# Second block's layer norms: first halves of the next two strips beside the last tile, and three rotating PSUM banks

## The diff under test

The memory attention's norm takes the banks of its products and turns in rotation from 5, 6 and 7. In three norms the next projection's first two strips are computed in two halves of 256 tokens: the first half of strip 0 is issued before the last tile's turn, that of strip 1 behind it, and the other halves after the norm, in banks 0 and 1. The three norms are the memory attention's in both layers (the next projection is the MLP's up) and the MLP's of layer 0 (next are the keys of layer 1). The weights of these strips are taken earlier: the up weights before the query projection of the memory attention, the key weights inside the MLP's norm, at tile 3. The mixers' norms keep their order.

```diff
-    def plan_turn(t):
+    def plan_turn(t, banks=None):
         for h in range(2):
-            b = bank()
+            b = next(banks) if banks else bank()
...
+    class FirstHalves:
+        def __init__(self):
+            self.w, self.tw, self.i = take(False)
+        def begin(self, s, turned):
+            pe.wait_ge(*self.tw)
+            pe.wait_ge(*turned)
+            pe.wait_ge(*psum_free[s])
+            self.half(s, 0)
+        def half(self, s, h):
+            return acc3(PS[:, s, h * 256:h * 256 + 256],
+                        [(cols3(self.w, k, s * 128, 128), cols3(xT, k, h * 256, 256)) for k in range(8)])
+    class NextSplit:
+        def __init__(self, i2):
+            self.i2 = i2
+        def plan(self):
+            self.read, self.i = mm.next(), taken["n"]
+            hl_free[self.i2] = self.read
+            plan_split(self.i)
...
     def project3_T(...):
+                if begun:
+                    begun.half(b, 1).then_inc(*mm.up())
+                    continue
...
     def residual(...):
+        places = itertools.cycle((5, 6, 7)) if ahead else None
                 for h in range(2):
-                    products[t, h] = (5 + h, psum_free[5 + h], ahead.group(t, h), None)
+                    b = next(places)
+                    products[t, h] = (b, psum_free[b], ahead.group(t, h, b), None)
-                turn_["bank"] = 4
-                turns[t - 1] = plan_turn(t - 1)
+                turns[t - 1] = plan_turn(t - 1, places)
...
+                if split and t == 3:
+                    dve_split(split.i)            # act_split(split.i) likewise on ScalarE
                 halves = range(1 if t in early else 0, 2)
...
+            turned = turns[1][1][6]
             if 3 in fill:
-                fill[3]()
+                fill[3](turned)
-            turns[3] = plan_turn(3)
+            turns[3] = plan_turn(3, places)
             turn(3)
+            if 4 in fill:
+                fill[4](turned)
             act_turn(turns[3])
             dve_turn_low(turns[3])
...
+        w, tw, i = take(False)
+        ups = FirstHalves()
         project3_T([... qa ...], scale=-0.125, early=xa_q[0])
-        w, tw, i = take(False)
-        residual(None, 3 * l + 1, fill={3: split_next}, ahead=MemoryTiles(...))
-        used(i, mm.last())
+        def behind_memory(turned):
+            used(i, mm.last())
+            ups.begin(0, turned)
+        residual(None, 3 * l + 1, fill={3: behind_memory, 4: lambda turned: ups.begin(1, turned)},
+                 ahead=MemoryTiles(...))
+        turn_["bank"] = 1
+        split_next()
...
-        def next_weights(i2, i3):
-            used(i2, mm.last())
-            used(i3, mm.last())
-            split_next()
+        def begin_keys(i2, i3, turned):
+            used(i3, mm.last())
+            begun["keys"] = FirstHalves()
+            begun["keys"].begin(0, turned)
+        def go_on(i2, i3, turned):
+            begun["keys"].begin(1, turned)
+            turn_["bank"] = 1
```

More of the change, by code:

```diff
@@ L1 @@
+import itertools
 import math
@@ L2393, in program, with project3_T @@
     m.then_inc(*gl.step())
-    def project3_T(strips, scale=1.0, early=None):
-        w, tw, i = early or take()
+    class FirstHalves:
[16 more added lines that the diff above has]
+            plan_split(self.i)
+    def project3_T(strips, scale=1.0, early=None, begun=None):
+        w, tw, i = (begun.w, begun.tw, begun.i) if begun else early or take()
         work = []
         for c0, m, dsts in strips:
-            b, on_v = bank(), dve_turn()
+            b, on_v = c0 // 128 if begun else bank(), dve_turn()
             work.append((c0, m, dsts, b, psum_free[b], on_v, mm.next(), (dv if on_v else ac).next()))
@@ L2432, in project3_T, with residual @@
         return work[-1][7]
-    def residual(products, n, more=True, scale=ALPHA, eps=LN_EPS, fill={}, ahead=None):
+    def residual(products, n, more=True, scale=ALPHA, eps=LN_EPS, fill={}, ahead=None, split=None):
         res, var, root, ready, turns, full = {}, {}, {}, {}, {}, {}
         gains = ld_gb.all()
+        places = itertools.cycle((5, 6, 7)) if ahead else None
         early = [] if ahead else [t for t in range(4) if not products[t, 0][2]]
@@ L2451, in residual @@
                 for h in range(2):
-                    products[t, h] = (5 + h, psum_free[5 + h], ahead.group(t, h), None)
+                    b = next(places)
+                    products[t, h] = (b, psum_free[b], ahead.group(t, h, b), None)
+            if split and t == 3:
+                split.plan()
             for h in range(1 if t in early else 0, 2):
@@ L2535, in dve @@
                     ahead.dve(t)
+                if split and t == 3:
+                    dve_split(split.i)
                 halves = range(1 if t in early else 0, 2)
@@ L2553, in act @@
                     ahead.act(t)
+                if split and t == 3:
+                    act_split(split.i)
                 act_root(t)
@@ L2562, in residual @@
         if more:
+            turned = turns[1][1][6]
             if 3 in fill:
-                fill[3]()
-            if ahead:
-                turn_["bank"] = 4
-            turns[3] = plan_turn(3)
+                fill[3](turned)
+            turns[3] = plan_turn(3, places)
             turn(3)
+            if 4 in fill:
+                fill[4](turned)
             act_turn(turns[3])
@@ L2575, in residual, with residual_tiles @@
         return ready
-    def residual_tiles(quarter, n, behind, **more):
+    def residual_tiles(quarter, n, fill={}, split=False, **more):
         firsts = mm.last()
@@ L2590, in groups @@
             elif t > 1:
-                quarter(t, 2, w2)
+                m = quarter(t, 2, w2)
+                if split and t == 3:
+                    m.then_inc(*mm.up())
             return quarter(t, 3, w3)
@@ L2595, in residual_tiles @@
         products.update({(t, 1): (t * 2 + 1, firsts, lambda t=t: groups(t), None) for t in range(4)})
-        return residual(products, n, fill={3: lambda: behind(i2, i3)} if behind else {}, **more), (i2, i3)
+        fill = {k: lambda turned, f=f: f(i2, i3, turned) for k, f in fill.items()}
+        return residual(products, n, fill=fill, split=NextSplit(i2) if split else None, **more), (i2, i3)
     ld_nsa, ld_cs = Loads(nc, "cmp_loaded"), Loads(nc, "cmp_halves_swapped")
@@ L2711, in tensor_outer, with group @@
                 self.tensor_out(t + 1)
-        def group(self, t, h):
+        def group(self, t, h, b):
             def products():
@@ L2716, in products @@
                 pe.wait_ge(*self.ready[t])
-                return acc(PS[:, 5 + h, :], [(self.oT[:, j, t * 128:t * 128 + 128], self.w[:, j, h * 512:h * 512 + 512])
-                                             for j in range(2)])
+                return acc(PS[:, b, :], [(self.oT[:, j, t * 128:t * 128 + 128], self.w[:, j, h * 512:h * 512 + 512])
+                                        for j in range(2)])
             return products
@@ L2790, in act_outer @@
                 self.act_out(t + 1)
+    begun = {}
     for l in range(2):
@@ L2820, in program @@
         g.memset(kcp, 0.0).then_inc(*gl.event())
-        project3_T([(j * 128, 128, [(kkT[:, j, :], 0, 128)]) for j in range(2)])
+        project3_T([(j * 128, 128, [(kkT[:, j, :], 0, 128)]) for j in range(2)], begun=begun["keys"] if l else None)
         for tok in evac_token():
@@ L3491, in program, with behind_mix @@
         xa_q = []
-        def behind_mix(i2, i3):
+        def behind_mix(i2, i3, turned):
             used(i2, mm.last())
@@ L3498, in behind_mix @@
             memory_part(1)
-        residual_tiles(mix, 3 * l, behind_mix, scale=2 * ALPHA, eps=4 * LN_EPS)
+        residual_tiles(mix, 3 * l, {3: behind_mix}, scale=2 * ALPHA, eps=4 * LN_EPS)
         if l == 0:
@@ L3507, in program @@
         qa = sb(B2 + 4096, 2, 512)
+        w, tw, i = take(False)
+        ups = FirstHalves()
         project3_T([(j * 128, 128, [(qa[:, j, :], 0, 128)]) for j in range(2)], scale=-0.125, early=xa_q[0])
         t_qa = evac_token()
-        w, tw, i = take(False)
-        residual(None, 3 * l + 1, fill={3: split_next}, ahead=MemoryTiles(B2, oT, qa, va, w, tw, t_qa))
-        used(i, mm.last())
+        def behind_memory(turned):
+            used(i, mm.last())
+            ups.begin(0, turned)
+        residual(None, 3 * l + 1, fill={3: behind_memory, 4: lambda turned: ups.begin(1, turned)},
+                 ahead=MemoryTiles(B2, oT, qa, va, w, tw, t_qa))
+        turn_["bank"] = 1
+        split_next()
         hdt = rounded(f"hd{l}", AREA, 2, 16, 512)
@@ L3518, in program, with up @@
         hd = (hdt[:, 0], hdt[:, 1])
-        def up(n):
-            w, tw, i = take()
+        def up(n, ups):
+            w, tw, i = (ups.w, ups.tw, ups.i) if ups else take()
             work = []
             for s in range(2):
-                b = bank()
+                b = s if ups else bank()
```

(15 more changed lines are left out.)

## The program it belongs to

```python
for l in range(DEPTH):                                   # 2
    y = hybrid_mixer(x, w_in[l], ...)                    # three attentions, gated and merged
    x = layer_norm(DN_ALPHA * x + y, ln_g[l, 0], ln_b[l, 0])
    y = memory_cross_attention(x, mem, xa_w_q[l], xa_w_kv[l], xa_w_o[l])
    x = layer_norm(DN_ALPHA * x + y, ln_g[l, 1], ln_b[l, 1])
    y = jnp.square(jax.nn.relu(x @ mlp_w_up[l])) @ mlp_w_down[l]   # 1024 -> 4096 -> 1024
    x = layer_norm(DN_ALPHA * x + y, ln_g[l, 2], ln_b[l, 2])
```

## The kernel as it stood

| what | value |
|---|---|
| time, median of 3 runs | 3231.25 us (3227.47 to 3234.06) |
| profiled execution, its own time | 3224.94 us |
| its span | 3223.1 us |
| TensorE matmuls busy (PE) | 2931.8 us, 91% |
| VectorE busy (DVE) | 1665.7 us, 52% |
| ScalarE busy (ACT) | 1068.3 us, 33% |
| strip products (L345, xT by HL), 3408 | 800.2 us |
| weight split, low part (L293, VectorE), mean of one | 2077 ns |
| weight split, high part (L286, ScalarE), mean of one | 1728 ns |

### Profiler output for the unedited kernel

How to read it: one execution, slowest core, us unless ns; L and a number is a source line. 1 busy time by engine, 2 the same in 40 slices (tenths; PEclk the granted TensorE clock), 3 DMA queues, 4 the chain that set the end, 5 groups by cost and what they waited for, 6 DMA issues and landing times.

```text
span 3223.1 us, 43211 instructions
## 1 busy us (share of the span) xinstructions
PE 2931.8 (91%) x17268; PEld 2341.2 (73%) x17268; DVE 1665.7 (52%) x3168; ACT 1068.3 (33%) x1869; POOL 446.8 (14%) x400
## 2 busy tenths in 40 slices
PE   5799989997997898999998899998899999889998
PEld 2377874787983486475888589897566688668988
DVE  6845656753577744735335532425555424643334
ACT  3333335113135522634232331311453322332231
POOL 3200013321004520402020000000221111000000
PEclk8999999998999998999999899999899999989999
DMA  5433220232233043021333232323211323132231
GB/s 166 143 123 105 92 72 1 79 92 90 66 90 50 26 119 82 7 67 53 100 100 108 66 93 91 95 89 68 62 41 33 98 86 111 40 105 92 86 97 67
DMA packets 245406, 261.98 MB, mean 81 GB/s; under 512 B 12802, under 2 KB 227954, under 8 KB 245080
## 3 DMA queue, kind: packets, MB, share of 16 engines
q1 hardware_dynamic: 227808, 203.93, 21.0%
q0 software_dynamic: 12528, 45.08, 4.1%
q10 hardware_dynamic: 4872, 10.21, 1.5%
HBM read 245.04 MB, written 13.11 MB: 80 GB/s over the span
## 4 chain that ended last, share of the span: by engine, by line
PE 56%; DVE 9%; issue 2%; ACT 2%; DMA 0%; POOL 0%; DVEq 0%; SPq 0%; ACTq 0%; POOLq 0%
PE PS L345 30%; PE PS L3560 11%; PE PS L155 4%; PE PS L1078 3%; PE PS L1091 3%; PE PS L1102 2%; PE PS L3474 2%; DVE S L1129 2%; DVE S L1157 1%; DVE HL L293 1%; DVE S L2473 1%; DVE S L2469 1%; PE PS L3236 1%; DVE S L2498 1%; DVE S L1150 1%
## 5 line engine op out<-in xcount | busy, mean ns | idle before, releaser
L345 PE MATMUL PS<-xT,HL 128*128 128x512 f32 (+1 forms) x3408 | 800.2, 396 | 19.9 <-DVE xT L2365 13.1
L293 DVE TENSOR_TENSOR HL<-S,HL 128x2048 fp32r<-128x2048 f32 (+1 forms) x204 | 422.8, 2077 | 708.9 <-ACT HL L286 707.1
L345 PEld LDWEIGHTS PS<-xT,HL 128*128 128x128 f32 (+1 forms) x3408 | 644.1, 190 | 170.1 <-DVE xT L2365 14.8
L286 ACT ACTIVATE HL<-S 128x2048 fp32r<-128x2048 f32 (+1 forms) x204 | 351.4, 1728 | 717.2 <-PE PS L3560 280.8
L3560 PE MATMUL PS<-HL,hd 128*128 128x256 f32 x3072 | 377.6, 286 | 11.3 <-DVE hd L3551 11.2
L3560 PEld LDWEIGHTS PS<-HL,hd 128*128 128x128 f32 x3072 | 376.0, 195 | 13.4 <-DVE hd L3551 12.9
L1188 ACT ACTIVATE S<-S,S 128x256 f32<-128x256 f32 (+5 forms) x292 | 189.2, 648 | 209.0 <-DVE S L1129 201.6
L1223 POOL TENSOR_SCALAR S<-S,S 128x512 f32<-128x512 f32 (+4 forms) x104 | 179.0, 1721 | 403.4 <-DVE S L1144 234.3
L1091 PEld LDWEIGHTS PS<-S,S 128*128 128x128 f32 (+1 forms) x1048 | 115.1, 142 | 144.9 <-issue 39.1
L1091 PE MATMUL PS<-S,S 128*128 128x128 f32 (+1 forms) x1048 | 171.5, 291 | 43.3 <-DVE S L1157 15.5
L345 PE MATMUL PS<-h_high,HL 128*128 128x512 f32 (+1 forms) x768 | 201.2, 348 | 0.1
(11 more groups left out here) (404 smaller groups left out, 3940.2 us busy)
## 6 DMA issues: line engine op xcount, KB each, us to landing
S<-in_mlp_w_up SPq DMA_DIRECT2D x32, 1024.0 KB, 5.7
S<-in_mlp_w_down SPq DMA_DIRECT2D x32, 1024.0 KB, 5.1
S<-in_w_in SPq DMA_DIRECT2D x28, 1024.0 KB, 5.2
S<-in_w_ada SPq DMA_DIRECT2D x24, 1024.0 KB, 5.1
S<-in_w_gate SPq DMA_DIRECT2D x24, 1024.0 KB, 5.2
S<-in_w_in SPq DMA_DIRECT2D x36, 512.0 KB, 5.2
S<-in_w_mix_out SPq DMA_DIRECT2D x8, 1024.0 KB, 5.7
spectra<-S POOLq DMA_DIRECT2D x24, 256.0 KB, 4.8
```

What stands on the lines that cost most here:

```text
L286: m = a.activation(high, raw, ACT.Copy)
L293: m = v.tensor_tensor(low, raw, high.bitcast(F32), ALU.subtract)
L345: m = pe.matmul(dst, l[x], r[y], start=(i == 0 and j == 0), stop=(i == n - 1 and j == 2))
```

## On the chip

Run time stayed within half a per cent, down by 0.29%.

| | time, median | runs |
|---|---|---|
| before | 3228.10 us | 6 (3218.82 to 3234.06) |
| after | 3218.66 us | 6 (3216.94 to 3220.24) |

The ratio is 0.9971, with a 95% interval of 0.9959 to 0.9984: faster by 9.4 us between the medians, where 28 had been forecast. The profiled execution of after took 3218.43 us, with a span of 3216.6 us.

What follows compares the result with a forecast made beforehand. TensorE was taken as the bound outside the layer norms, the last tile's chain inside the three changed norms. Two memory norms at 13.3 us (27) plus MLP norm 3 made 30, taken as 28 of 3231: 3203 us, range 3191 to 3217.

Steps and rivals of the forecast that it cites:

- The weights behind the keys: Behind the MLP norm: the following weights lose their split ahead, so TensorE may wait some 3 us for them.
- The MLP norm's part: Layer 0's MLP norm: 5.5 us of matmuls move, perhaps 2 of slowness, against about 2 and 3; net 3 us.
- The early split of the up weights: Memory norms: the up weights' split, moved ahead of the query evacuations, fits beside the query products; no cost given.
- The end of the memory norms: Around the last turn: 5.5 us of matmuls fill idling, first strip's 3 us excess mostly goes; 8 us a norm.
- The three banks: Memory norm products, tiles 2 and 3: about 4 us of waits and perhaps half of 2.6 slowness go; 5.3 a norm.
- The sum: Two memory norms 27 us and MLP norm 3: 30 us of 3231, taken as 28 for possible weight waits.
- The way to the other side: Weight splits too late in all three places and half matmuls slowed: gains eaten, ending near 3240 us; slower 0.03.

## Review

### Why the prediction was wrong

The direction was right, the size was not: 3203 us (3191 to 3217) was forecast, and 3218.66 measured. The main cause is that the change took the split of the weights behind the keys out of its place ahead of time. Put behind VectorE's wait for the key blocks, it left TensorE idle for 10.66 us; with that split alone put ahead again, the changed kernel took 3206.54 us, 12.1 less. The second cause is the early split of the up weights, which waited for a load in layer 0; with a 2 MB load moved out of its way, and nothing else, the changed kernel took 3209.05 us, 9.6 less.

- **The weights behind the keys.** The prediction saw that they lose their split ahead, and priced TensorE's wait for them at some 3 us, little more than the 2.36 us that VectorE's half of the split takes. This is the step that failed: the wait was 10.66 us. What the late split cost here was not its length but everything that now stood ahead of it on its engine. On VectorE that was the second key strip's copy (ended 2213.52), a wait of 4.51 us for the swapped keys to come by DMA, and 2.75 us of block sums; only then came the split's 2.36 us, although ScalarE had its half ready at 2212.48. The Trainium skill says, in "PSUM — Partial Sum Buffer", section "Engine vs sequencer instructions", that the queues of ScalarE, VectorE and GpSimd are strictly first in, first out. The trace agrees: the split started at 2220.93, 8.45 us after its input was ready, when the last block sum was done.
- **The MLP norm's part.** A net gain of 3 us was forecast (its terms, 5.5 and 2 less 2 and 3, make 2.5). With the late split it lost 3.1 us from layer 0's second up strip to layer 1's second query strip (402.9 us against 399.8). With the split put ahead it gained 6.5 (393.3); kernels that run the same steps there differ by up to 3.5. The half strips themselves did what was forecast: from the last low half of a turn to the copy of the second key strip it took 6.9 us instead of 14.6, 7.7 less, where 7.5 were expected.
- **The early split of the up weights.** The prediction said that it fits beside the query products. In layer 1 it did: the scores waited 0.78 us, as before. In layer 0 it did not, and this is the second step that failed: on both engines the split waited for its load, the evacuations of the queries stood behind it, and the scores (TensorE's first products with the queries) waited 6.19 us instead of 0.99. The kernel before issued the load at the same place but split only some 69 us later, so the load's length didn't matter there, and the prediction has no term for it. It took 13.7 us, with a 2 MB bias load beside it; with the bias load moved behind the norm the split began 8.2 us after the issue, and the wait was 0.99 us again. The Trainium skill's "DMA: Bandwidth & Descriptors", section "Queues, rings and completion order", says that each DMA engine takes turns between the queue rows for which it has work, packet by packet. The trace agrees as far as it goes: one queue moved 2 MB for the bias, the other 1 MB of output weights and then the 1 MB of up weights, and both ended at about 1763.4 us (1750.08 + 13.3 and 1749.68 + 13.7).
- **The end of the memory norms.** 8 us a norm were forecast, from idle time filled and a slow first strip sped up. From the last sum to the second up strip the changed kernel took 16.2 us in layer 1, 7.2 less than before's 23.4 (2855.41 - 2831.96), and 14.7 in layer 0, 8.7 less than 23.3. Every other profile with the half strips shows 14.7 or 16.2 us there, and the one with the three banks alone 22.5 and 22.6, so this term holds, as the half strips' own.
- **The three banks.** 5.3 us a norm were forecast. In the products themselves 4.0 us of waits and 2.2 of slowness went in layer 1. With the banks alone, in the kernel before, the time fell by 10.1 us between the medians, with an interval of 6.8 to 18.7 (from the ratio, times 3228.24). The term holds within that; no single profile sizes it, as from the first scores to the last sum the three banks took anything from 46.1 to 52.7 us, and before 50.4 and 52.7.
- **The sum.** With the three banks alone the kernel before took 3218.18 us, as much as with the whole change: what the half strips gave was lost again in the two waits. Two repairs, the split behind the keys put ahead and the bias load moved, took the changed kernel from 3218.66 to 3194.56 us. The terms for the memory norms and for the half strips were thus not too large; what failed were the two places at which a weight split stands in line with a wait: behind one at the keys, and as the one that waits at the queries.
- **The way to the other side.** The prediction named it: splits too late in all three places, and slow half matmuls. It came true in one place. Behind both memory norms the second halves and the strips after them ran without a wait, and 24 half matmuls took 3.07 us, 0.13 us each, little over half of a whole one's 0.23 (48 took 11.27 us).

Open is why the bias load, moved alone, gave 9.6 us, where the stretch from layer 0's query products to its second up strip got only 6.1 shorter. Single profiles can't settle it: up to the end of layer 0's query products all seven kernels run the same 9294 matmuls, and took between 1756.5 and 1764.7 us for it.

### What to carry to other kernels

When a change takes a piece of work earlier for one consumer, follow the look-ahead that it replaces: here a helper had quietly prepared the chunk behind the one in use, and the new path did not. Price a moved instruction by what stands ahead of it on its engine, waits of others included, not by its own length. And when a split or copy is issued earlier, ask when its load lands, and what else is on the DMA engines just then.

### What the runs showed of the hardware

The granted clock made the same instructions differ by more than a term of the sum. In the kernel with the banks alone, the memory norms of layers 0 and 1 run the same steps; from the first scores to the last sum they took 47.4 us (1763.08 to 1810.43) and 51.9 us (2778.71 to 2830.60). Busy time by stretch in these two norms (window, its length, busy us and counts of PE, PEld, DVE, ACT, POOL, then granted clock as a share of full speed, DMA share, GB/s):

```profile
1763.00:1787.00 24.00, 18.75 (x88) 14.18 (x89) 8.37 (x14) 10.04 (x32) 0.00 (x0) 0.72 0.00 1
1787.00:1811.00 24.00, 20.41 (x106) 13.01 (x104) 20.59 (x43) 10.19 (x23) 0.00 (x0) 1.00 0.00 1
2778.00:2804.00 26.00, 20.11 (x91) 15.11 (x92) 8.98 (x16) 12.06 (x34) 0.00 (x0) 0.72 0.00 1
2804.00:2831.00 27.00, 24.31 (x103) 16.33 (x101) 20.10 (x40) 10.23 (x22) 0.00 (x0) 0.83 0.00 1
```

The first parts, with TensorE busy for 18.75 of 24 and 20.11 of 26 us, both had 0.72, a mix of the levels 1.2 and 2.4 GHz. In the second parts layer 0 had the full 2.4 GHz and layer 1 0.83 on average, and that stretch was some 3 us longer. The eight matmuls that turn a tile show it directly: 1.04 us each time in layer 0's second part, and 1.91 at 2813.51 and 2823.75 in layer 1's, where the granted clock from 2814 to 2817 was 0.52, near the level of 1.2 GHz. One profile of each kernel is thus not enough to size a term of 2 to 5 us in a stage where TensorE often waits; here the waits in brackets and the medians of several runs said more.
